# Eight-core decoder layer: second-FFN gate tiles in float32r and bf16 parts, weight splits ordered by lead time, statistics moved into the last jobs

## The chip, the cores and the metric

The kernel runs on the 8 cores of one Trainium2 chip, as one launch of the same program on every core with each core's own data. The metric is device time in microseconds of the slowest core. The profile below is of one execution, on that slowest core. Engines are TensorE (PE, its weight loads are PEld), VectorE (DVE), ScalarE (ACT), GpSimd (POOL) and SyncE (SP), which issues the weight loads.

## The reference

One layer of a decoder over a prompt of 1024 tokens and 8 sample tokens, in float32. What matters here:

```python
def ffn_half(x, g, wg, wu, wd):
    return x + 0.5 * swiglu(rms_norm(x, g), wg, wu, wd)   # silu(h @ wg) * (h @ wu) @ wd

x = ffn_half(x, g_ffn1, w1_gate, w1_up, w1_down)
u = rms_norm(x, g_mix)
qkv, z, qm, gates = split_proj(u, w_in)
a_out, b_out, c_out, states = mix_fn(qkv, z, qm)   # dilated attention, pooling, attention to 256 memory tokens
x = x + merge(a_out, b_out, c_out, gates, w_oa, w_ob, w_oc, w_out)
x = ffn_half(x, g_ffn2, w2_gate, w2_up, w2_down)
y = rms_norm(x, g_final)                           # model width 1024, FFN width 2816
```

The outputs are y and the new keys, values, pooling and memory states.

## The kernel before, in words

**Who does what.** Each core owns 130 token columns (`NOWN`: 128 prompt tokens, its sample token and a spare) and recomputes the first FFN for the 704 columns (`T`) that its attention reaches; no core waits for another. Activations are kept transposed: 128 features on the partitions, tokens along the columns, so that the width of 1024 is 8 blocks (`KD`) and the FFN width of 2816 is 22 (`FT`).

**The weight stream.** All weights come as 209 tiles of 128 x 1024 float32 (512 KB, eight blocks of 128 x 128) in a fixed order. SyncE issues the loads in that order; each tile goes to a slot given by a planner at build time, and a load waits until the tile that had the slot before is released, or, for the first tile of a slot that was other memory, for what had been there. `X_SLOT` is such a slot, over the memory of `x`: its first tile (75, used by job 9) is loaded once all eight features of the second norm have their low parts, and every later load stands behind it in SyncE's queue.

**Split tiles.** For wide matmuls a tile is used in parts: ScalarE copies it to float32r (`split_one`, "high"), VectorE subtracts that from the tile and keeps the rest in bf16 ("low", L1171), and for tiles of the memory/key stage and behind it ScalarE makes a bf16 copy of the high part (`top_one`, "top", L948). Activations are split alike. One block then takes a float32r matmul of the two high parts and bf16 matmuls for the corrections (weight low times activation top, weight top times activation low). Tiles that meet only the 130 own columns (`for_own`) aren't split: they are used in plain fp32, where one matmul shows as two instructions.

**Stages on TensorE**, with the profile's times: gate and up of the first FFN, feature by feature (0 to 342 us; per feature a gate take, an up take and the product on VectorE); its down product (344 to 509), which needs the hidden tiles in parts, high by ScalarE and low by VectorE (`hid_low`, a CAST and a subtraction); then 155 **jobs**, each of which fills one of four PSUM banks and is taken by VectorE: memory keys (jobs 0 to 3) and values (4 to 7, two tiles each), keys (8 to 15), queries, values, pooling input, memory queries, branch gates, branches, out (95 to 102, one per block of x), gate and up of the second FFN in turn (`gate2`, `up2`, 103 to 146) and its down product (`down2`, 147 to 154). Attention and the sums for the norms stand between jobs. The low parts of the first two hidden tiles (`hid_low(0)` and `hid_low(1)`) are made within the gate and up loop, beside its last two features; the others in the down loop.

**What sets the order around the change.** Each engine runs its instructions in the order written. Ahead of each job ScalarE and VectorE make the splits up to a tile that `fetches` gives (`FETCH_HIGH`, `FETCH_LOW`): as many tiles as have a free slot by then. Beside the takes of the memory jobs, four features of the second norm are finished: a sum into `ssum`, then the low part. `mix_stats` turns `ssum` into a mean after job 6; ScalarE takes the roots and VectorE a reciprocal over 128 x 704 (`rstd`) ahead of the take of job 8. In the out jobs ScalarE makes `u_own` (x times the norm's gain, in float32) and its square, from which the second FFN's statistics are made after the first gate job; the norm's scale is applied when a job is taken. At the end, eight matmuls on the squares of x give the last statistics, then come a root, a reciprocal and y = x times gain times scale, one block at a time.

## Time and profile before

| | |
|---|---|
| median of 3 runs | 898.11 us (897.52 to 901.3) |
| the profiled execution | 897.85 us, of which the slowest core's span is 896.0 |
| spans of the 8 cores | 886.2 to 896.0 us |
| mean granted TensorE clock of the 8 cores | 0.982 (slowest core) to 0.995 |
| TensorE busy, of the slowest core's span | 875.3 us (98%) |
| VectorE, ScalarE, GpSimd busy | 420.8 (47%), 243.9 (27%), 67.7 (8%) |
| moved from and to memory | 125.13 MB, mean 140 GB/s |

A timeline row gives start, duration, engine, line, operation, output and inputs, partitions x elements, the count of instructions that it groups, and in brackets the idle time ahead with what ended it. The granted clock is a share of full speed: 1.00 is 2.4 GHz, 0.50 is 1.2 GHz. Line numbers are those of the kernel before, unless said otherwise.

### The profile page before, as it was taken

Reading aid. Unit: us, or ns where it says so; the run is one execution under the profiler, and the core shown is the slowest. Engines: PE = TensorE matmul, PEld = TensorE weight load, DVE = VectorE, ACT = ScalarE, POOL = GpSimd, SP = SyncE. Lnnn points to the kernel's source line nnn. Section 1 sums busy time; section 2 is a strip of 40 time slices with the busy share of each in tenths; the row PEclk is TensorE's granted clock in tenths of the full one; section 3 lists DMA queues with packets and bytes.
Section 4 is the critical chain, followed back from the end, with each engine's and each line's share of the span. In section 5 each row is a group of like instructions: output and inputs, shape, how many; then the busy total and the mean of one; then the engine's idle time right before and its main releaser. Section 6 shows DMA issues by size and latency. Waiting matters only on the chain.

```text
span 896.0 us, 14314 instructions; the slowest of 8 cores (886.2 to 896.0 us)
## 1 busy us (share of the span) xinstructions
PE 875.3 (98%) x6288; PEld 712.1 (79%) x6288; DVE 420.8 (47%) x660; ACT 243.9 (27%) x341; POOL 67.7 (8%) x100
## 2 busy tenths in 40 slices
PE   8999999999999998999999978999999999999996
PEld 7777777777777776666677766888798999999996
DVE  6965444444444446666767885253424224211112
ACT  6522121212121213333335564063111221200010
POOL 0700000000000000000020000015252100000000
PEclk9999999999999999999999986999989999999999
DMA  8321122222222222222232215386755679899960
GB/s 248 112 72 56 62 72 72 71 71 71 71 72 71 73 74 66 71 71 71 71 119 94 91 51 194 104 251 222 241 165 178 236 244 314 261 303 330 319 227 25
DMA packets 50958, 125.13 MB, mean 140 GB/s; under 512 B 4363, under 2 KB 22939, under 8 KB 50607
## 3 DMA queue, kind: packets, MB, share of 16 engines
q1 hardware_dynamic: 47664, 112.31, 38.9%
q0 software_dynamic: 2944, 11.19, 4.0%
q10 hardware_dynamic: 288, 0.72, 0.4%
q8 instruction: 50, 0.82, 0.4%
q14 instruction: 12, 0.10, 0.0%
HBM read 119.29 MB, written 4.91 MB: 139 GB/s over the span
## 4 chain that ended last, share of the span: by engine, by line
PE 91%; DVE 4%; ACT 2%; DMA 2%; issue 1%; SPq 0%; DVEq 0%; ACTq 0%
PE ps L869 15%; PE ps L584 14%; PE ps L591 13%; PE ps L592 13%; PE ps L666 6%; PE ps L670 6%; PE ps L671 5%; PE ps L897 4%; PE ps L883 2%; PE ps L844 2%; PE ps L846 2%; PE ps L847 2%; PE ps L888 2%; DMA w_low_full<-in_w_stream 1%; PE ps L704 1%; PE ps L724 1%
## 5 line engine op out<-in xcount | busy, mean ns | idle before, releaser
L591 PE MATMUL ps<-u_half,w_low_half 128*128 128x352 bf16 (+4 forms) x768 | 230.6, 313 | 0.9 <-DVE u_half L1192 0.7
L592 PE MATMUL ps<-u_half,w_low_half 128*128 128x352 bf16 (+5 forms) x736 | 219.9, 312 | 0.0
L584 PE MATMUL ps<-u,w_high 128*128 128x352 f32 (+4 forms) x768 | 150.7, 337 | 0.1
L1171 DVE TENSOR_TENSOR w_low_half<-w_low_full,w_high 128x1024 bf16<-128x1024 f32 x81 | 106.0, 1311 | 67.2 <-ACT w_high L943 67.0
L584 PEld LDWEIGHTS ps<-u,w_high 128*128 128x128 f32 x768 | 123.9, 188 | 6.2 <-issue 0.8
L591 PEld LDWEIGHTS ps<-u_half,w_low_half 128*128 128x128 bf16 x768 | 75.0, 98 | 48.1 <-issue 1.9
L670 PE MATMUL ps<-u_half,w_low_half 128*128 128x352 bf16 x336 | 104.4, 318 | 0.0
L671 PE MATMUL ps<-u_half,w_low_half 128*128 128x352 bf16 x336 | 102.6, 313 | 0.0
L666 PE MATMUL ps<-u,w_high 128*128 128x352 f32 x336 | 101.2, 382 | 0.0
L943 ACT ACTIVATE w_high<-w_low_full 128x1024 fp32r<-128x1024 f32 x81 | 84.7, 1051 | 59.0 <-DMA w_low_full<-in_w_stream 59.0
L592 PEld LDWEIGHTS ps<-u_half,w_low_half 128*128 128x128 bf16 x736 | 72.2, 98 | 32.6
L869 PE MATMUL ps<-u_own,w_low_full 128*128 128x130 f32 x656 | 80.5, 281 | 0.0
L869 PEld LDWEIGHTS ps<-u_own,w_low_full 128*128 128x128 f32 x656 | 77.5, 195 | 2.5 <-issue 2.5
L1020 ACT ACTIVATE act_tmp<-act_tmp 128x704 f32<-128x704 f32 x22 | 17.4, 791 | 218.4 <-DVE act_tmp L1245 212.3
L666 PEld LDWEIGHTS ps<-u,w_high 128*128 128x128 f32 x336 | 57.0, 190 | 8.6
L670 PEld LDWEIGHTS ps<-u_half,w_low_half 128*128 128x128 bf16 x336 | 32.5, 97 | 29.7
L1176 DVE CAST w_low_half<-w_high 128x1024 bf16<-128x1024 f32 x64 | 48.6, 759 | 2.2
L1245 DVE TENSOR_TENSOR act_tmp<-ps,rstd 128x704 f32<-128x704 f32 x20 | 17.8, 891 | 64.8 <-PE ps L592 64.8
L1013 ACT ACTIVATE u<-hid_full 128x704 fp32r<-128x704 f32 x42 | 30.9, 782 | 59.9 <-PE ps L671 56.7
L671 PEld LDWEIGHTS ps<-u_half,w_low_half 128*128 128x128 bf16 x336 | 33.3, 99 | 8.6
L1226 DVE TENSOR_TENSOR u_half<-hid_full,u 128x704 bf16<-128x704 f32 x42 | 38.7, 920 | 0.0
L869 PE MATMUL ps<-u_own,hid_full 128*128 128x130 f32 x304 | 36.1, 274 | 0.0
(306 smaller groups left out, 1032.6 us busy)
## 6 DMA issues: line engine op xcount, KB each, us to landing
w_low_full<-in_w_stream SPq DMA_DIRECT2D x137, 512.0 KB, 4.2
hid_full<-in_w_stream SPq DMA_DIRECT2D x33, 512.0 KB, 6.9
u_full<-in_w_stream SPq DMA_DIRECT2D x18, 512.0 KB, 6.6
x_full<-in_w_stream SPq DMA_DIRECT2D x14, 512.0 KB, 5.7
gates_full<-in_w_stream SPq DMA_DIRECT2D x5, 512.0 KB, 4.0
x_full<-in_x SPq DMA_DIRECT2D x6, 352.0 KB, 9.9
out_k<-hid_full POOLq DMA_DIRECT2D x1, 1284.0 KB, 11.1
w_low_full<-in_w_stream SPq DMA_DIRECT2D x4, 256.0 KB, 8.5
```

The lines of the kernel that those rows point to most:

```text
L584: pe.matmul(out, w[0], act[:, k, 0, cols], start=first, stop=False)
L591: pe.matmul(out, w[1], act16[:, k, 1, cols], start=False, stop=False)
L592: return pe.matmul(out, w[2], act16[:, k, 0, cols], start=False, stop=last)
L666: pe.matmul(out, weight(t, 4 * e + b // 2)[0], hid_parts(first + e)[0][:, cols], start=n == 0 and e == 0, stop=False)
L670: pe.matmul(out, w[1], parts[:, 1, cols], start=False, stop=False)
L671: last = pe.matmul(out, w[2], parts[:, 0, cols], start=False, stop=n == FT // 2 - 1 and e == 1)
L869: last = pe.matmul(own_out, own_weight(job.tiles[0], k), u_own[:, k, :], start=k == 0, stop=k == KD - 1)
L897: last = pe.matmul(own_out, own_weight(t, (FT * at[0] + f) % KD), h2[:, f, :], start=f == 0, stop=f == FT - 1)
L943: act.activation(tile_high[SLOT[t]], tile_raw[SLOT[t]], ACT.Copy).then_inc(w_split_high, 1)
L1171: low = dve.tensor_tensor(tile_low[SLOT[t]], tile_raw[SLOT[t]], tile_high[SLOT[t]].bitcast(F32), ALU.subtract)
L1176: dve.tensor_copy(tile_high16[SLOT[t]], tile_high[SLOT[t]].bitcast(F32)).then_inc(w_split_low, 1)
L1226: dve.tensor_tensor(pair[:, 0, :], hid_f[:, e % FT, :], part.bitcast(F32), ALU.subtract).then_inc(hs_low, 1)
```

## The change

1. **Gate tiles of the second FFN** (22 of them) are split into float32r high and bf16 low parts. A gate job is now 8 float32r matmuls of 260 columns (the high part of x times gain, and its rest, side by side) and 8 bf16 matmuls of 130 columns (weight low times the bf16 copy of x times gain, `u2_top`); it has no bf16 copy of the weight. The take adds the two halves with a reduce ahead of the scaling. In the out jobs ScalarE makes `u2_high` and `u2_topped` beside `u_own` and the square, VectorE `u2_low`. Gate tiles can't use one of the slots (`K_SLOT`). Up tiles stay in fp32.
2. **Splits by lead time.** `fetches` no longer splits a tile as soon as its slot is free, but stops at 10 us (high) or 8 us (low and top) of planned job time ahead.
3. **Late features** of the second norm are finished beside jobs 0, 1, 3 and 5 rather than 0, 2, 4 and 6; the planner takes the X slot as free after job 5.
4. **hid_low** of the first two hidden tiles moves from behind the up take of features 20 and 21 to ahead of their gate take.
5. **The end**: the statistics of a block are made right after the next down job; ScalarE multiplies x by the last gain after each; y is two products of four blocks each, stored in two halves.

```diff
-def fetches(least):
+def fetches(least, lead):
...
         while t + 1 < NT:
+            if sum(job_time(JOBS[n]) for n in range(j, first_job[t + 1])) > lead:
+                break
             b = BEFORE[t + 1]
...
-FETCH_HIGH, FETCH_LOW = fetches(1), fetches(2)
+FETCH_HIGH, FETCH_LOW = fetches(1, 10.0), fetches(2, 8.0)
...
+def job_time(job):
+
+    if job.kind in ("mem_k", "mem_v", "z"):
+        return 3.9
+    if job.kind == "k":
+        return 3.9 * job.at[3] / 384
+    if job.kind == "v":
+        return 2.8
+    if job.kind == "branch":
+        return 0.22 * BRANCH_K[job.at[0]]
+    if job.kind == "down2":
+        return 4.9
+    return 0.3 if job.kind == "pool" else 1.8
...
+LATE_FEATURES = (0, 1, 3, 5)
...
-SLOT_AFTER = {X_SLOT: LAST_MEM - 1, M_SLOTS[0]: FILL + MEM_WEIGH, M_SLOTS[1]: FIRST["gate2"] - 1, M_SLOTS[2]: FIRST["gate2"] - 1,
+SLOT_AFTER = {X_SLOT: LATE_FEATURES[-1], M_SLOTS[0]: FILL + MEM_WEIGH, M_SLOTS[1]: FIRST["gate2"] - 1, M_SLOTS[2]: FIRST["gate2"] - 1,
...
+        if T_GU2 <= t < T_DOWN2 and (t - T_GU2) % 2 == 0:
+            free.remove(K_SLOT)
...
+                elif job.kind == "gate2":
+                    for k in range(KD):
+                        if at[0] == 0:
+                            pe.wait_ge(sem("u2_low"), k + 1)
+                            pe.wait_ge(sem("u2_topped"), k + 1)
+                        pe.matmul(ps[:, bank, 0:2 * NOWN], weight(job.tiles[0], k)[0],
+                                  u2_parts[:, k, :, :].rearrange("p s t -> p (s t)"), start=k == 0, stop=False)
+                    for k in range(KD):
+                        last = pe.matmul(own_out, weight(job.tiles[0], k)[1], u2_top[:, k, :], start=False,
+                                         stop=k == KD - 1)
-                elif job.kind in ("q", "qm", "gate", "gate2", "up2"):
+                elif job.kind in ("q", "qm", "gate", "up2"):
...
+                if job.kind == "down2" and at[0]:
+                    last_stat(at[0] - 1)
...
+                    act.activation(u2_parts[:, d, 0, :], x_own[:, d, :], ACT.Copy, scale=g_of(3, d)).then_inc(sem("u2_high"), 1)
                     act.activation(u_own[:, d, :], x_own[:, d, :], ACT.Copy, scale=g_of(3, d)).then_inc(sem("u_own_made"), 1)
+                    act.activation(u2_top[:, d, :], x_own[:, d, :], ACT.Copy, scale=g_of(3, d)).then_inc(sem("u2_topped"), 1)
...
+                if f >= FT - 2:
+                    hid_low(f - FT + 2)
                 b = 4 * (f % 2)
...
-                if f >= FT - 2:
-                    hid_low(f - FT + 2)
...
-                    dve.tensor_tensor(pair[:, f % 2, :], own_src, rstd[:, 0:NOWN], ALU.mult).then_inc(job_taken, 1)
+                    order.then_wait(dve.tensor_reduce(pair[:, 6 + f % 2, :], src[:, 0:2 * NOWN].rearrange("p (s t) -> p t s", s=2),
+                                                      AX_X, ALU.add))
+                    dve.tensor_tensor(pair[:, f % 2, :], pair[:, 6 + f % 2, :], rstd[:, 0:NOWN], ALU.mult
+                                      ).then_inc(job_taken, 1)
...
-                if j < LAST_MEM and j % 2 == 0:
-                    d = 4 + j // 2
+                if j in LATE_FEATURES:
+                    d = 4 + LATE_FEATURES.index(j)
...
-            for k in range(KD):
-                dve.scalar_tensor_tensor(y[:, k, :], x_own[:, k, :], g_of(4, k), rstd[:, 0:NOWN], ALU.mult, ALU.mult
-                                         ).then_inc(sem("y_made"), 1)
+            for half in range(2):
+                of = slice(KD // 2 * half, KD // 2 * (half + 1))
+                dve.wait_ge(sem("y_gained"), KD // 2 * (half + 1))
+                dve.tensor_tensor(y[:, of, :], y[:, of, :], rstd[:, 0:NOWN].unsqueeze(1).to_broadcast([P, KD // 2, NOWN]),
+                                  ALU.mult).then_inc(sem("y_made"), 1)
```

What this makes of the order at three places is shown in rows of the programs, each with the line, the operation, output and inputs, the shape, the semaphores that it waits for and a count.

VectorE at the last feature of the first FFN's gate and up loop, before. L1245 is the gate take, L1251 the up take, L1257 the product with silu, L1171 and L1176 split a weight tile, L1225 and L1226 are `hid_low(1)`:

```order
L1245 TENSOR_TENSOR act_tmp<-ps,rstd 128x704 [waits gate_done]
L1171 TENSOR_TENSOR w_low_half<-w_low_full,w_high 128x1024 [waits w_split_high]
L1176 CAST w_low_half<-w_high 128x1024 [waits dve_order]
L1251 TENSOR_TENSOR hid_full<-ps,rstd 128x704 [waits up_done]
L1225 CAST gates_half<-gates 128x704 [waits hs_high]
L1226 TENSOR_TENSOR gates_half<-hid_full,gates 128x704
L1257 TENSOR_TENSOR hid_full<-hid_full,act_tmp 128x704 [waits gu_taken,silu_done]
```

The same feature after, with L1304, L1310 and L1314 for the takes and the product and L1282, L1283 for `hid_low(1)`:

```order
L1282 CAST gates_half<-gates 128x704 [waits hs_high]
L1283 TENSOR_TENSOR gates_half<-hid_full,gates 128x704
L1304 TENSOR_TENSOR act_tmp<-ps,rstd 128x704 [waits gate_done]
L1228 TENSOR_TENSOR w_low_half<-w_low_full,w_high 128x1024 [waits w_split_high]
L1233 CAST w_low_half<-w_high 128x1024 [waits dve_order]
L1310 TENSOR_TENSOR hid_full<-ps,rstd 128x704 [waits up_done]
L1314 TENSOR_TENSOR hid_full<-hid_full,act_tmp 128x704 [waits gu_taken,silu_done]
```

The pair for the second hidden tile has moved from behind the up take to ahead of the gate take.

VectorE at the start of the memory jobs, before. L1171 are splits, L1400 and L1401 the reciprocals for the memory norm, L1419 takes of memory-key jobs, L1486, L1191 and L1192 one late feature:

```order
L1171 TENSOR_TENSOR w_low_half<-w_low_full,w_high 128x1024 [waits w_split_high] x3
L1400 RECIPROCAL gates_full<-gates_full 128x256 [waits mem_rooted]
L1401 RECIPROCAL small<-small 128x4
L1419 TENSOR_TENSOR hid_full<-ps,gates_full 128x256 [waits job_done,dve_order]
L1486 TENSOR_TENSOR ssum<-ssum,act_tmp 128x704 [waits x_summed,squared]
L1191 CAST u_half<-u 128x704 [waits u_high]
L1192 SCALAR_TENSOR_TENSOR u_half<-x_full,gain,u 128x704
L1419 TENSOR_TENSOR hid_full<-ps,gates_full 128x256 [waits job_done]
L1171 TENSOR_TENSOR gates_half<-gates_full,gates 128x1024 [waits w_split_high]
L1419 TENSOR_TENSOR hid_full<-ps,gates_full 128x256 [waits job_done]
```

The same place after (L1228 splits, L1463 and L1464 the reciprocals, L1482 takes, L1556, L1248 and L1249 a feature):

```order
L1228 TENSOR_TENSOR w_low_half<-w_low_full,w_high 128x1024 [waits w_split_high]
L1463 RECIPROCAL gates_full<-gates_full 128x256 [waits mem_rooted]
L1464 RECIPROCAL small<-small 128x4
L1482 TENSOR_TENSOR hid_full<-ps,gates_full 128x256 [waits job_done,dve_order]
L1556 TENSOR_TENSOR ssum<-ssum,act_tmp 128x704 [waits x_summed,squared]
L1248 CAST u_half<-u 128x704 [waits u_high]
L1249 SCALAR_TENSOR_TENSOR u_half<-x_full,gain,u 128x704
L1482 TENSOR_TENSOR hid_full<-ps,gates_full 128x256 [waits job_done]
L1556 TENSOR_TENSOR ssum<-ssum,act_tmp 128x704 [waits x_summed,squared]
L1248 CAST u_half<-u 128x704 [waits u_high]
L1249 SCALAR_TENSOR_TENSOR u_half<-x_full,gain,u 128x704
L1228 TENSOR_TENSOR w_low_half<-w_low_full,w_high 128x1024 [waits w_split_high] x2
```

The splits of tiles 70 and 71, which job 4 uses, have moved from ahead of the reciprocals to behind the first two takes and their features.

ScalarE in the last two out jobs and at the first gate job, after (L1206 to L1209 are the high part, `u_own`, the bf16 copy and the square of one block, L997 the high part of a weight tile, L1012 the load of the root's table, L1008 the root):

```order
L1012 ACT_TABLE_LOAD
L1012 ACTIVATE warm<-eps 128x1
L1206 ACTIVATE hid<-x_own,gain 128x130 [waits job_taken]
L1207 ACTIVATE u_own<-x_own,gain 128x130
L1208 ACTIVATE hid_half<-x_own,gain 128x130
L1209 ACTIVATE x_full<-x_own 128x130
L997 ACTIVATE w_high<-w_low_full 128x1024 [waits w_in1]
L1206 ACTIVATE hid<-x_own,gain 128x130 [waits job_taken]
L1207 ACTIVATE u_own<-x_own,gain 128x130
L1208 ACTIVATE hid_half<-x_own,gain 128x130
L1209 ACTIVATE x_full<-x_own 128x130
L1008 ACTIVATE rstd<-ps,eps 128x130 [waits meaned,stored]
```

Before, the same stretch held the table load, then `u_own` and the square of each block alone; the high part, the bf16 copy and the weight tile are new between them.

## Rows read from the trace of the kernel before

**Rows 1.** The page's head: span and instructions of the slowest core.

```profile
span 896.0 us, 14314 instructions; the slowest of 8 cores (886.2 to 896.0 us)
```

**Rows 2.** Windows: width, busy of PE PEld DVE ACT POOL, clock, DMA share, GB/s.

```profile
344.90:348.30 3.40, 3.40 (x13) 2.08 (x12) 3.37 (x6) 2.42 (x3) 0.00 (x0) 0.50 0.00 1
529.20:536.00 6.80, 5.49 (x24) 4.08 (x24) 3.79 (x8) 1.57 (x2) 0.00 (x0) 0.50 0.00 0
800.00:820.00 20.00, 20.00 (x181) 20.00 (x180) 3.37 (x12) 1.87 (x6) 0.00 (x0) 1.00 1.01 331
```

**Rows 3.** Timelines of PE and DVE at the hand-over to the first down product.

```profile
344.11 0.56 PE L666 MATMUL ps<-gates,w_high 128*128 128x352 f32 x2 [2.27 <-issue]
...
334.52 0.89 DVE L1245 TENSOR_TENSOR act_tmp<-ps,rstd 128x704 f32<-128x704 f32 x1 [2.57 <-PE ps L592]
...
342.69 0.52 DVE L1225 CAST gates_half<-gates 128x704 bf16<-128x704 f32 x1
343.12 0.89 DVE L1226 TENSOR_TENSOR gates_half<-hid_full,gates 128x704 bf16<-128x704 f32 x1
```

**Rows 4.** Timeline of PE, jobs 4 to 11.

```profile
521.16 1.19 PE L844 MATMUL ps<-w_high,hid 128*128 128x256 f32 x8
...
522.20 0.28 PE L846 MATMUL ps<-w_low_half,hid_half 128*128 128x256 bf16 x1
...
523.88 1.20 PE L844 MATMUL ps<-w_high,hid 128*128 128x256 f32 x8
...
529.97 1.19 PE L844 MATMUL ps<-gates,hid 128*128 128x256 f32 x4 [3.13 <-ACT w_low_half L948]
...
554.91 2.90 PE L584 MATMUL ps<-u,x 128*128 128x384 f32 x8 [4.25 <-ACT x_half L948]
...
565.26 1.70 PE L584 MATMUL ps<-u,w_high 128*128 128x386 f32 x8
```

**Rows 5.** Timeline of DVE in the memory and key jobs.

```profile
518.76 1.75 DVE L1400 RECIPROCAL gates_full<-gates_full 128x256 f32<-128x256 f32 x1
...
520.57 0.42 DVE L1419 TENSOR_TENSOR hid_full<-ps,gates_full 128x256 f32<-128x256 f32 x1
...
523.01 0.42 DVE L1419 TENSOR_TENSOR hid_full<-ps,gates_full 128x256 f32<-128x256 f32 x1
...
552.83 4.53 DVE L1411 RECIPROCAL rstd<-rstd 128x704 f32<-128x704 f32 x1
```

**Rows 6.** Timelines of ACT and SP in the same stage.

```profile
515.24 0.26 ACT L1057 ACTIVATE small<-ps,eps 128x4 f32<-128x4 f32 x1
...
538.10 0.33 SPq L557 DMA_DIRECT2D x_full<-in_w_stream  x1
...
545.40 1.06 ACT L943 ACTIVATE x<-x_full 128x1024 fp32r<-128x1024 f32 x1 [14.63 <-DMA x_full<-in_w_stream]
```

**Rows 7.** Timeline of PE: matmuls of one column, then of 130 columns, in fp32.

```profile
726.24 1.84 PE L806 MATMUL ps<-s_turned,u_full 128*128 128x1 f32 x16
...
767.42 1.95 PE L869 MATMUL ps<-u_own,w_low_full 128*128 128x130 f32 x16
769.21 1.95 PE L931 MATMUL ps<-x_full,mean 128*128 128x130 f32 x16
```

**Rows 8.** The page's costliest groups: x count, busy us, mean ns, idle before.

```profile
L1171 DVE TENSOR_TENSOR w_low_half<-w_low_full,w_high 128x1024 bf16<-128x1024 f32 x81 | 106.0, 1311 | 67.2 <-ACT w_high L943 67.0
...
L591 PEld LDWEIGHTS ps<-u_half,w_low_half 128*128 128x128 bf16 x768 | 75.0, 98 | 48.1 <-issue 1.9
...
L869 PEld LDWEIGHTS ps<-u_own,w_low_full 128*128 128x128 f32 x656 | 77.5, 195 | 2.5 <-issue 2.5
```

**Rows 9.** Timeline of ACT in the out jobs.

```profile
764.99 1.28 ACT L958 ACT_TABLE_LOAD   x1
```

**Rows 10.** Timelines of PE and DVE at the end.

```profile
887.36 1.95 PE L936 MATMUL ps<-x_full,mean 128*128 128x130 f32 x16
...
890.75 2.21 DVE L1515 SCALAR_TENSOR_TENSOR x_full<-x_own,gain,rstd 128x130 f32<-128x130 f32 x8
```

More of the change, by code:

```diff
@@ L177, in jobs @@
     return out
+BRANCH_K = (NPOOL, 2, MH)
 JOBS = jobs()
@@ L255, in for_own, with in_parts, is_split @@
     return T_Q <= t < T_V or t >= T_QM
+def in_parts(t):
+    return T_GU2 <= t < T_DOWN2 and (t - T_GU2) % 2 == 0
+def is_split(t):
+    return not for_own(t) or in_parts(t)
 def split_count(t):
-    return sum(not for_own(n) for n in range(t + 1))
-def fetches(least):
+    return sum(is_split(n) for n in range(t + 1))
+def job_time(job):
[11 more added lines that the diff above has]
+def fetches(least, lead):
     out = []
+    first_job = {}
+    for j, job in enumerate(JOBS):
+        for t in job.tiles:
+            first_job.setdefault(t, j)
     for j, job in enumerate(JOBS):
@@ L502, in until @@
                 while self.n <= min(t, NT - 1):
-                    if not for_own(self.n):
+                    if is_split(self.n):
                         self.one(self.n)
@@ L575, in ready @@
             def ready(t):
-                if for_own(t):
+                if not is_split(t):
                     pe.wait_ge(w_in[SLOT[t]], 16 * (USES[t] + 1))
@@ L808, in mem_weigh, with last_stat @@
                 last.then_inc(sem("sm_weighed"), 1)
+            def last_stat(k):
+                pe.wait_ge(sem("squared2"), KD + k + 1)
+                return pe.matmul(ps[:, 5, 0:NOWN], mean[:, :], sq2[:, k, :], start=k == 0, stop=k == KD - 1)
             for j, job in enumerate(JOBS):
@@ L932, in _ @@
                     last.then_inc(sem("meaned"), 1)
-            for k in range(KD):
-                pe.wait_ge(sem("squared2"), KD + k + 1)
-                last = pe.matmul(ps[:, 5, 0:NOWN], mean[:, :], sq2[:, k, :], start=k == 0, stop=k == KD - 1)
-            last.then_inc(sem("meaned"), 1)
+            last_stat(KD - 1).then_inc(sem("meaned"), 1)
         @block.scalar
```

30 lines of the change are left out of this document (22 added, 8 removed).

## The prediction

> **What bounds the kernel now.** I read the page's head first: the slowest core, core 4, spans 896.0 us [rows 1] of a profiled execution of 897.85 us, 0.26 us under the median of the three runs (898.11). The sum below is made against 897.85; a difference of 0.5% (4.5 us) is about the least that a measurement of this kernel tells from no change. TensorE is busy 98% of the span, so nothing that another engine saves counts unless TensorE waits for it or its own work shrinks. The second view is the windows, for the granted clock: it is 1.00 nearly everywhere, but 0.50 (the 1.2 GHz level) in stretches that each begin shortly after an idle time of TensorE: one of 3.4 us from 344.9 and one of 6.8 from 529.2 [rows 2], with two more like the second up to 560. Work at half clock takes twice as long, so such a stretch costs up to 1.7 or 3.4 us beside the idle time ahead of it. Third, the timelines around those places: they are the hand-over from gate/up to down in the first FFN and the memory/key stage; in the second FFN TensorE simply streams fp32 matmuls, and the weight stream runs at a DMA share of 1.01 [rows 2]. The change touches all of these, and the end.
>
> **A. The hand-over at 342 us (hid_low moved).** TensorE idles 2.27 us before the first down matmul at 344.11. VectorE's timeline tells why: the low part of the second hidden tile is made by a CAST at 342.69 and a TENSOR_TENSOR from 343.12 [rows 3], which stand behind the last up take. The change puts that pair at the start of feature 20 and 21, ahead of the gate take. Its cover there is the idle time of 2.57 us that VectorE has before the gate take at 334.52 [rows 3]; the pair takes 0.43 + 0.89 = 1.3 us, so it costs nothing, and were that cover gone it would delay the gate take by at most 1.3 us, which VectorE gives back in the idle time ahead of its next take. What is late next? The next two hidden tiles are needed one weight tile later, some 7 us on; their pairs follow 1.3 us earlier than before, which leaves them about 1 us. The idle time goes (2.27) and I expect the half clock behind it to go (1.7): **-4.0**. Bounds: -2.3 if the slow stretch comes anyway, -4.0.
>
> **B. The memory/key stage (splits by lead time, late features moved, X tile earlier).** Before, TensorE starts job 4 without a wait at 521.16, idles 3.13 us before 529.97 behind the bf16 top copy of ScalarE and 4.25 us before 554.91 behind the same copy of the X tile, and reaches job 11 at 565.26 [rows 4]. The X tile's load is issued at 538.10, once the last feature's low part is done, and ScalarE takes it up at 545.40 [rows 6]: 7.3 us from issue to use. TensorE gets it 9.5 us after that, since copies of later tiles and the roots are in front.
>
> After, by the new order on VectorE: one split, the reciprocals, then take 0 and take 1 with a feature behind each, and only then the two splits of tiles 70 and 71 that job 4 needs. A take with its feature takes 2.44 us (520.57 to 523.01 [rows 5]). The roots of ScalarE end at 515.5 [rows 6]; the reciprocals (518.76 to 520.57 [rows 5]) bring take 0 to 517.3, two features end at 522.2, the first split (1.2 to 1.3 [rows 8]) ends at 523.4 and its top copy (about as long as a split's copy, 1.06 [rows 6]) at 524.5. Job 4, on TensorE at 521.16 before, starts near 524.6 and waits another 0.6 for tile 71: a **new stall** of about 4.0 us, where before there was none. Jobs 4 and 5 take 2.72 each (521.16 to 523.88 [rows 4]); they end at 530.7, the last feature's low part 2.8 us later, so X is issued at 533.6 instead of 538.10: 4.5 earlier. ScalarE now has only one split and one top copy in front of job 9, so job 9 starts 3.6 us after the landing (1.06 + 1.2 + 1.06 and hand-overs) instead of 9.5. But the reciprocal of rstd, 4.53 us of VectorE [rows 5], now stands ahead of the split of tile 77, which job 11 needs: landing + 3.5 (X parts), + 1.5 (roots, small), + 1.1 + 1.2 (split of tile 76), + 0.5, + 4.5 (reciprocal), + 1.1 (own columns, take 8), + 1.2 + 1.0 (split and top of tile 77) = 15.5 us. Job 11 stood 19.9 us after the landing before: 4.4 earlier. Together 8.9 us earlier, less what the clock takes: jobs 4 and 5 follow a stall and so does job 11; half clock costs 1.7 to 3.4 after each, 3.4 to 6.8 in all. Middle: **-3.8**. Bounds: -8.9 (no half clock) and 0 (the new stalls are a few us longer, below).
>
> **C. Gate tiles of the second FFN.** 22 jobs of 16 fp32 instructions in 1.79 us (767.42 to 769.21 [rows 7]) become 8 f32r matmuls of 260 columns and 8 bf16 ones of 130. For f32r the nearest row is the memory job: eight of 256 columns from 521.16 to 522.20 [rows 4], 130 ns each; 260 columns by the same ratio 132, eight 1.06. Its sixteen bf16 of 256 columns take 522.20 to 523.88, 105 ns each. For 130 columns there is no row. Lower bound: in proportion to columns, 53 ns. Upper bounds: the bf16 weight load is recorded at 98 ns [rows 8], and if it can't hide under a short matmul a pair costs that. The fp32 loads are recorded at 195 ns [rows 8], yet sixteen fp32 matmuls of a single column take 1.84 us at 726.24 [rows 7], at most 115 ns each: a load takes no more than 0.59 of what it is recorded at. By that ratio a bf16 load is at most 58 ns, near the streaming time, so I take 55: 0.44. A gate job is then 1.50 and saves 0.29; over 21 jobs -6.1. At 98 ns it is 1.84, and loses 0.05 a job (+1.1).
>
> The Trainium skill, page "TensorE: Matmul & The Clock Gate", section "Back-to-back issue gap", speaks against my 55: it gives about 81 ns for each of a stream of load and matmul pairs with 128 columns. By it, as an estimate, a gate job is 1.71 us, saves 0.08, and the whole part gives 1.7 instead of 6.1. No run here shows a stream of 130 columns in bf16, so that is open.
>
> What it adds elsewhere: 22 splits of VectorE (1.2 to 1.3 each [rows 8]) and ScalarE (1.06 each), one per 3.3 us, beside engines that in this stretch are busy 3.37 and 1.87 us of 20 [rows 2]: hidden. Takes grow by one reduce of about 0.4 us; the four banks cover it. In the out stage ScalarE has four instructions per column block instead of two (0.3 to 0.4 each), three splits and the table load of 1.28 us at 764.99 [rows 9]. Its queue is full from the sixth block on: by adding up the order, the last top part is ready at 770.7, and the first gate job, which before ended at 769.21, ends near 771.4: **+2.2**, and +1.7 if half clock follows. In all -6.1 + 2.2 + 1.7 = **-2.2** (bounds -6 and +5). Loads: 331 GB/s [rows 2] is 1.58 us for a tile of 512 KB, and a gate/up pair will want one per (1.50 + 1.79) / 2 = 1.65: the stream still keeps up, barely.
>
> **D. The end.** Before, eight statistics run from 887.36, the eight products of y take from 890.75 for 2.21 us [rows 10], and the store follows. After, six of the statistics (0.22 each) stand ahead of the last down job and push it to 888.7; add, square and the last statistic are now in line behind it, so the root starts about 1.0 later; two products of 520 columns (0.89 for 704 columns [rows 3], so 0.66 each) instead of 2.21 save 0.9, and the second half of the store is smaller. **-0.1**; bounds +0.8 and -1.
>
> **Sum.** 897.85 - 4.0 - 3.8 - 2.2 - 0.1 = **887.8 us**.
>
> **Rivals.** *R1, gates not cheaper.* The bf16 pairs cost 98 ns, as the recorded load has it: part C is +1.1 + 3.9 = +5.0, the sum 895.0. For it: every bf16 matmul in the trace stands in a stream whose spacing of 105 ns is above 98, so none shows a load being hidden by less. Against: the fp32 load, recorded at 195 and passed every 115 or less. Half of the way (76 ns, near the page's figure): 0.12 a job, 891.
>
> *R2, the middle keeps its gain.* The slow stretches after the new stalls don't come, or fall into time in which TensorE would wait anyway (jobs 9 and 10 stand ahead of a stall): part B is -8.9, the sum 882.7.
>
> *R3, the middle gives nothing.* VectorE's features run later than I add up, job 4 stalls 6 us and more, and each stall brings 3.4 us: part B is about 0, the sum 891.6. With R1 it would be within 0.5% of before.
>
> *R4, the weight stream becomes the bound (slower).* The second FFN has 66 tiles in a row at a DMA share of 1.01. If the splits, which read and write the same memory as the transfers, or the slot that gate tiles may no longer use slow the stream, TensorE runs at the stream's pace: each 0.1 us per tile costs 6.6 us. It decides once a tile takes 1.65 us; at 1.95 us (269 GB/s) the 66 tiles lose 20 and the time is 907.6, at 1.87 it passes +0.5%. For it: share 1.01, no reserve. Against: 331 GB/s is met now, and nothing in the load order changes but slots.
>
> **How the numbers follow.** Chances: the forecast 0.5, R2 0.13, R1 0.17, R3 0.13, R4 0.07. Faster by over 0.5% (under 893.6) are the forecast, R2, most of R3 and half of R1: 0.80; the other half of R1 and the mixtures lie within 0.5%: 0.14; slower: 0.06. The range reaches from R2 (881.5) to R1 (895.0); the likeliest case alone from 884 to 892.
>
> **What would show it.** A: no idle time of TensorE at the first down matmul and clock 1.00 behind it. B: job 4 idle about 4 us, X issued 5 us sooner relative to the stage's start, a stall before job 11 behind the low split of tile 77. C: a gate job of 1.50 us between two up jobs of 1.79, bf16 spacing near 55 ns, and a wait for ScalarE inside the first. D: the store issued about as long after the last down job as before. It is wrong if gate jobs take 1.8, if TensorE waits for loads in the second FFN, or if the slow stretches after the stalls are longer than 6.8 us.

## The result, and the profile after

The changed kernel takes 0.9857 of the time before (95% interval 0.9831 to 0.9884, undisturbed runs of both): some 885.9 us against a median of 898.75, 12.8 us less. The forecast was 887.8, 10.1 less than the profiled execution. Runs in which a die stood at a lower clock than the other are left out of this and all ratios below. The profiled execution took 884.66 us; its slowest core is now core 3.

The page's head, after:

```profile
span 882.9 us, 14416 instructions; the slowest of 8 cores (876.6 to 882.9 us)
PE 863.8 (98%) x6288; PEld 701.2 (79%) x6288; DVE 456.0 (52%) x706; ACT 272.8 (31%) x387; POOL 67.1 (8%) x100
```

Against [rows 1] the slowest core has lost 13.1 us. VectorE and ScalarE have more to do, TensorE less. The cores reach their first down matmul at times that differ by some us from run to run, so the sharpest comparison is stage by stage. This table takes the first matmul of each stage from the traces, and means over the eight cores (us):

| stage | before | after | e1 | e2 | e3 | e4 | e10 | e11 |
|---|---|---|---|---|---|---|---|---|
| start to first down matmul | 344.9 | 342.4 | 346.5 | 343.3 | 343.8 | 343.4 | 342.9 | 342.2 |
| down matmul to job 0 | 164.9 | 163.7 | 164.8 | 163.7 | 163.7 | 163.7 | 163.7 | 163.7 |
| job 0 to job 11 | 52.9 | 48.6 | 48.1 | 53.0 | 49.0 | 48.5 | 47.1 | 41.7 |
| job 11 to first gate job | 199.8 | 200.1 | 200.2 | 201.2 | 200.2 | 199.5 | 200.5 | 200.4 |
| gate and up, second FFN | 80.6 | 77.3 | 77.5 | 77.7 | 80.6 | 77.7 | 77.7 | 74.6 |
| second down product to end | 48.1 | 47.8 | 47.8 | 47.8 | 47.8 | 48.1 | 47.8 | 47.8 |

Means fall by 11.2 us. The first row carries the variation of the start; in the fifth and sixth the cores of a run differ only by the half-clock stretches that they meet. The slowest cores differ by 13.1 us, of which 2.5 lie between job 11 and the first gate job (202.2 on core 4 before, 199.7 on core 3 after), where the means don't fall: that much depends on which core is the slowest.

**The hand-over.** Windows of the changed kernel (columns as in [rows 2]):

```profile
343.40:347.00 3.60, 3.60 (x26) 2.51 (x24) 3.09 (x4) 1.48 (x2) 0.00 (x0) 1.00 0.36 138
522.40:529.20 6.80, 5.63 (x26) 4.65 (x27) 5.16 (x8) 6.38 (x7) 0.00 (x0) 0.50 0.01 2
800.00:820.00 20.00, 20.00 (x200) 19.72 (x200) 13.30 (x25) 7.83 (x13) 0.00 (x0) 1.00 1.01 311
```

and its timelines there, of TensorE and VectorE:

```profile
343.45 0.61 PE L707 MATMUL ps<-gates,w_high 128*128 128x352 f32 x2
...
332.71 0.52 DVE L1282 CAST gates_half<-gates 128x704 bf16<-128x704 f32 x1
333.15 0.89 DVE L1283 TENSOR_TENSOR gates_half<-hid_full,gates 128x704 bf16<-128x704 f32 x1
336.41 0.89 DVE L1304 TENSOR_TENSOR act_tmp<-ps,rstd 128x704 f32<-128x704 f32 x1 [2.37 <-PE ps L633]
```

The first down matmul carries no idle time, where [rows 3] has 2.27, and the clock behind it is 1.00. The pair of `hid_low` sits in the idle time ahead of the gate take, which still ends with 2.37 us to spare.

**The memory/key stage.** TensorE, then VectorE, then SyncE and ScalarE of core 3, where job 0 starts at 507.13:

```profile
523.57 2.05 PE L889 MATMUL ps<-w_high,hid 128*128 128x256 f32 x8 [4.41 <-ACT w_low_half L1002]
...
535.62 2.41 PE L731 MATMUL ps<-mean,ssum 128*128 128x2 f32 x22
...
546.31 1.71 PE L625 MATMUL ps<-u,x 128*128 128x384 f32 x8
...
557.45 1.64 PE L625 MATMUL ps<-u,w_high 128*128 128x386 f32 x8 [2.77 <-ACT w_low_half L1002]
```

```profile
519.98 2.36 DVE L1228 TENSOR_TENSOR w_low_half<-w_low_full,w_high 128x1024 bf16<-128x1024 f32 x2
...
549.42 4.53 DVE L1474 RECIPROCAL rstd<-rstd 128x704 f32<-128x704 f32 x1
...
554.99 1.22 DVE L1228 TENSOR_TENSOR w_low_half<-w_low_full,w_high 128x1024 bf16<-128x1024 f32 x1
```

```profile
534.54 0.33 SPq L596 DMA_DIRECT2D x_full<-in_w_stream  x1
...
542.23 1.06 ACT L997 ACTIVATE x<-x_full 128x1024 fp32r<-128x1024 f32 x1 [5.49 <-DMA x_full<-in_w_stream]
```

Both new stalls are where the prediction put them: 4.41 us at job 4, behind the top copy of a tile whose split VectorE begins only at 519.98, and 2.77 at job 11, behind the split of tile 77, which waits for the reciprocal of 4.53 us. The waits at jobs 6 and 9 of [rows 4] are gone. One more half-clock stretch stands between the two stalls, behind no idle time: on every core the clock falls to 0.50 for 3.4 us, on core 3 at 539.4, shortly after the 22 matmuls of two columns at 535.62 (the sums of `mix_stats`). The mean clock of this window is 0.75:

```profile
536.00:542.90 6.90, 6.90 (x47) 6.06 (x47) 0.04 (x1) 1.41 (x2) 0.00 (x0) 0.75 0.99 255
```

**The first gate jobs.** TensorE, then ScalarE (L913 is the float32r, L916 the bf16 part of a gate job, L924 an up job):

```profile
757.15 1.45 PE L913 MATMUL ps<-hid,w_high 128*128 128x260 f32 x7
760.27 0.36 PE L913 MATMUL ps<-hid,w_high 128*128 128x260 f32 x1 [1.68 <-ACT hid_half L1208]
...
766.15 1.20 PE L913 MATMUL ps<-hid,w_high 128*128 128x260 f32 x8
767.19 0.64 PE L916 MATMUL ps<-hid_half,w_low_half 128*128 128x130 bf16 x8
767.67 2.00 PE L924 MATMUL ps<-u_own,w_low_full 128*128 128x130 f32 x16
769.43 1.19 PE L913 MATMUL ps<-hid,w_high 128*128 128x260 f32 x8
```

```profile
755.71 1.28 ACT L1012 ACT_TABLE_LOAD   x1
...
758.20 1.04 ACT L997 ACTIVATE w_high<-w_low_full 128x1024 fp32r<-128x1024 f32 x1
...
759.74 0.39 ACT L1208 ACTIVATE hid_half<-x_own,gain 128x130 bf16<-128x130 f32 x1
```

Eight float32r matmuls take 1.04 us (766.15 to 767.19), eight bf16 ones 0.48: **60 ns each**. A gate job is 1.52 us, an up job 1.76. The last matmul of the first gate job waits 1.68 us for the last bf16 copy, which stands behind a table load and a weight split on ScalarE.

**The end**, TensorE and VectorE:

```profile
877.00 0.49 PE L854 MATMUL ps<-x_full,mean 128*128 128x130 f32 x2 [0.84 <-ACT x_full L1218]
...
878.93 1.31 DVE L1587 TENSOR_TENSOR x_full<-x_full,rstd 128x520 f32<-128x520 f32 x2
```

The two products take 1.31 us against 2.21 in [rows 10].

### The profile page after: what moved, and what is told of

Same layout as the page of the kernel before. It is cut to its first block, busy times and chain, and to the rows that moved or that the text cites. A ratio compares the mean times of both kernels' runs of the same rounds, so it can differ in the third digit from the quotient of the medians.

```text
span 882.9 us, 14416 instructions; the slowest of 8 cores (876.6 to 882.9 us)
## 1 busy us (share of the span) xinstructions
PE 863.8 (98%) x6288; PEld 701.2 (79%) x6288; DVE 456.0 (52%) x706; ACT 272.8 (31%) x387; POOL 67.1 (8%) x100
## 4 chain that ended last, share of the span: by engine, by line
PE 88%; DVE 5%; ACT 3%; DMA 2%; SPq 1%; issue 1%; DVEq 0%; ACTq 0%
PE ps L625 14%; PE ps L632 13%; PE ps L633 12%; PE ps L924 12%; PE ps L707 6%; PE ps L711 6%; PE ps L712 5%; PE ps L952 4%; PE ps L913 2%; PE ps L938 2%; PE ps L889 2%; PE ps L891 2%; PE ps L892 2%; DMA x_full<-in_x 1%; PE ps L916 1%; PE ps L745 1%
## 5 line engine op out<-in xcount | busy, mean ns | idle before, releaser
L1228 DVE TENSOR_TENSOR w_low_half<-w_low_full,w_high 128x1024 bf16<-128x1024 f32 x92 | 117.4, 1278 | 78.2 <-ACT w_high L997 78.2
L997 ACT ACTIVATE w_high<-w_low_full 128x1024 fp32r<-128x1024 f32 x92 | 96.3, 1050 | 71.3 <-DMA w_low_full<-in_w_stream 71.3
L924 PE MATMUL ps<-u_own,w_low_full 128*128 128x130 f32 x480 | 60.5, 282 | 0.0
L924 PEld LDWEIGHTS ps<-u_own,w_low_full 128*128 128x128 f32 x480 | 57.2, 195 | 2.5 <-issue 2.5
L1304 DVE TENSOR_TENSOR act_tmp<-ps,rstd 128x704 f32<-128x704 f32 x20 | 17.8, 891 | 63.4 <-PE ps L633 63.4
L1283 DVE TENSOR_TENSOR u_half<-hid_full,u 128x704 bf16<-128x704 f32 x42 | 38.6, 920 | 0.0
L1310 DVE TENSOR_TENSOR hid_full<-ps,rstd 128x704 f32<-128x704 f32 x20 | 17.7, 885 | 35.2 <-PE ps L633 35.2
```

Source lines behind the costliest of these rows:

```text
L924: last = pe.matmul(own_out, own_weight(job.tiles[0], k), u_own[:, k, :], start=k == 0, stop=k == KD - 1)
L997: act.activation(tile_high[SLOT[t]], tile_raw[SLOT[t]], ACT.Copy).then_inc(w_split_high, 1)
L1228: low = dve.tensor_tensor(tile_low[SLOT[t]], tile_raw[SLOT[t]], tile_high[SLOT[t]].bitcast(F32), ALU.subtract)
L1283: dve.tensor_tensor(pair[:, 0, :], hid_f[:, e % FT, :], part.bitcast(F32), ALU.subtract).then_inc(hs_low, 1)
```

## The experiments

Differences to the changed kernel are those of two ratios to before, 0.1% being 0.9 us; their intervals add to some 4 us either way, so the stage table is the finer instrument.

### Four parts undone, one at a time

**e1, `hid_low` back.**

```diff
-                if f >= FT - 2:
-                    hid_low(f - FT + 2)
                 b = 4 * (f % 2)
...
                                   ALU.mult).then_inc(sem("gu_taken"), 1)
+                if f >= FT - 2:
+                    hid_low(f - FT + 2)
```

> The changed kernel with hid_low of the first two hidden tiles put back behind the up take. Theory (the prediction's part A): the idle time of about 2.3 us at the first down matmul and 3.4 us of half clock behind it (1.7 us) come back: 2.3 to 4.0 us slower than the changed kernel, which stands at 0.9857 of before (about 885.3 us), so 887.5 to 889.5, ratio 0.988 to 0.990. Rival: the hand-over was hidden anyway (the next low parts wait as long): no more than 0.5 us, ratio 0.986.

Measured: 0.9911 (0.9895 to 0.9927), 4.9 us slower than the changed kernel. TensorE's timeline at the first down matmul, on the slowest core:

```profile
349.67 0.40 PE L707 MATMUL ps<-gates,w_high 128*128 128x352 f32 x1 [2.26 <-issue]
```

The same 2.26 us are back, and on five of eight cores the down product takes 165.3 us or more instead of 163.7. The theory holds, though the ratio is a little above the expected range. (In the profiled execution the slowest core, core 1, also waits 4.59 us for a weight split at 29.9 us, where no other core waits over 2; that this is the reason is not shown.)

**e2, order and late features of the memory stage back.**

```diff
-LATE_FEATURES = (0, 1, 3, 5)
+LATE_FEATURES = (0, 2, 4, 6)
...
-            if sum(job_time(JOBS[n]) for n in range(j, first_job[t + 1])) > lead:
+            if t + 1 >= T_GATE and sum(job_time(JOBS[n]) for n in range(j, first_job[t + 1])) > lead:
```

> The changed kernel with splits of the tiles ahead of the branch gates ordered as before (as soon as a slot is free) and the late features back at jobs 0, 2, 4 and 6; the gate tiles keep their lead times. Theory (part B): the wait at job 4 goes, those at jobs 6 and 9 and the three half-clock stretches come back, X is loaded some 4 us later: 4 to 7 us slower than the changed kernel, 889 to 892, ratio 0.990 to 0.994. Rival: the new stalls of 4.4 and 2.8 us take back what the order gave: within 1 us, ratio 0.985 to 0.987.

Measured: 0.9934 (0.9917 to 0.9950), 6.9 us slower. The stage from job 0 to job 11 is 53.0 us again, as before. The X tile's load is issued 27.6 us after job 0 on the mean of the cores, which is 1.0 us later than in the changed kernel, not the 4 that were expected. The stage's waits on TensorE, on core 5:

```profile
529.08 0.71 PE L889 MATMUL ps<-gates,hid 128*128 128x256 f32 x4 [3.13 <-ACT w_low_half L1002]
535.14 1.42 PE L646 MATMUL ps<-ssum,mean 128*128 128x352 f32 x4 [1.47 <-DVE ssum L1556]
552.32 2.90 PE L625 MATMUL ps<-u,x 128*128 128x384 f32 x8 [4.93 <-ACT x_half L1002]
```

**e3, gate tiles back to fp32.** The bf16 and float32r matmuls, the extra copies of ScalarE and `u2_low` are gone, `gate2` is again a job like `up2`:

```diff
-    return T_GU2 <= t < T_DOWN2 and (t - T_GU2) % 2 == 0
+    return False
...
-                elif job.kind in ("q", "qm", "gate", "up2"):
+                elif job.kind in ("q", "qm", "gate", "gate2", "up2"):
...
```

> The changed kernel with the second FFN's gate tiles back in fp32, all else kept. Theory (part C): gate jobs take 1.79 us instead of 1.51, and the wait in the first gate job (1.7 us, on most cores with a half-clock stretch) goes: 2.6 to 4.4 us slower, 888 to 890, ratio 0.989 to 0.991. Rival: the second FFN is bound by the weight stream, so the shorter jobs gave nothing and only the wait counts: 1.7 to 3.4 us faster than the changed kernel, 882 to 883.6, ratio 0.982 to 0.984.

Measured: 0.9893 (0.9877 to 0.9909), 3.2 us slower; the stage is 80.6 us on all eight cores, 77.3 on the mean with the parts. The theory holds, the rival (the stream binds) doesn't.

**e4, the end back.**

```diff
-                if job.kind == "down2" and at[0]:
-                    last_stat(at[0] - 1)
...
-            last_stat(KD - 1).then_inc(sem("meaned"), 1)
+            for k in range(KD):
+                last = last_stat(k)
+            last.then_inc(sem("meaned"), 1)
...
```

> The changed kernel with the end as before: eight statistics after the last down job, eight products, one store. Theory (part D, about 0.1 us): within 0.5 us of the changed kernel, ratio 0.985 to 0.987. Rival: the shorter products and the halved store are worth their 0.9 us and the moved statistics cost nothing: 1 us slower, ratio 0.987.

Measured: 0.9873 (0.9852 to 0.9894), 1.4 us slower, less than the intervals can tell from nothing. The stage decides: 48.1 us against 47.8, so part D is worth 0.3.

### The waits that the change makes

**e10, the lead limit alone undone** (the second edit of e2, without the first).

> The changed kernel with the splits ahead of the branch gates ordered as before (as soon as a slot is free), but the late features at jobs 0, 1, 3 and 5 and the X tile's slot as in the change. Theory: part B's gain comes from the earlier features, which let the X tile load sooner, while the lead limit only made the two new stalls: the waits at jobs 4 and 11 are gone, and it is as fast as the changed kernel or up to 5 us faster, ratio 0.980 to 0.986 where the changed kernel stands at 0.986. Rival: the lead limit gives the gain, since splits without it stand ahead of features and takes: 3 us slower or more, ratio 0.989 to 0.994.

Measured: 0.9852 (0.9832 to 0.9871): the same as the changed kernel. Waits on TensorE, on core 1:

```profile
529.81 0.94 PE L889 MATMUL ps<-gates,hid 128*128 128x256 f32 x4 [4.41 <-ACT w_low_half L1002]
546.71 2.50 PE L625 MATMUL ps<-u,x 128*128 128x384 f32 x8 [1.99 <-ACT x_half L1002]
```

The waits at jobs 4 and 11 are gone, but the 4.41 us have moved to job 6, and on five of the eight cores some 2 more stand at job 9. Against e2, from which it differs by the earlier features alone, the stage is 5.9 us shorter; 2.4 of this is the X tile's issue, at 25.2 us after job 0 rather than 27.6. So part B's gain is that of the earlier features; the lead limit moved a stall and gave nothing in this stage (48.6 us with it, 47.1 without). The lead limit with the features in their old places was not run.

**e5, e6, e7, e8: the changed kernel again, and two reorderings**, on another chip, on which before took 928.27 us.

> The changed kernel itself, once more, beside the three that follow. All theories: the ratio of the first measurement, 0.9857 (0.983 to 0.988), about 885.3 us.

Measured: 0.9814 (0.9794 to 0.9833), against 0.9857 on the first chip; the two intervals just touch. The likely reason is the clock, below.

e6 alters ScalarE's order in the out jobs:

```diff
-                splits.until(FETCH_HIGH[j])
+                if j != FIRST["gate2"] - 1:
+                    splits.until(FETCH_HIGH[j])
...
-                if j in (FIRST["gate2"] - 2, FIRST["down2"] + 1):
+                if j in (FIRST["out"] + 1, FIRST["down2"] + 1):
...
                     act.activation(u2_parts[:, d, 0, :], x_own[:, d, :], ACT.Copy, scale=g_of(3, d)).then_inc(sem("u2_high"), 1)
-                    act.activation(u_own[:, d, :], x_own[:, d, :], ACT.Copy, scale=g_of(3, d)).then_inc(sem("u_own_made"), 1)
                     act.activation(u2_top[:, d, :], x_own[:, d, :], ACT.Copy, scale=g_of(3, d)).then_inc(sem("u2_topped"), 1)
                     act.activation(sq2[:, d, :], x_own[:, d, :], ACT.Square).then_inc(sem("squared2"), 1)
+                    act.activation(u_own[:, d, :], x_own[:, d, :], ACT.Copy, scale=g_of(3, d)).then_inc(sem("u_own_made"), 1)
                     if d == KD - 1:
+                        splits.until(FETCH_HIGH[j])
```

> The changed kernel with ScalarE's order in the out jobs altered: the table for the root is loaded in the second out job, each block's bf16 copy comes right behind its high part, and the last weight split comes behind the last block. Theory (part C: the wait in the first gate job is ScalarE's queue): the idle time of 1.7 us there falls under 0.5 and with it the half clock behind it on most cores: 1.3 to 3.4 us faster than the changed kernel, ratio 0.982 to 0.984. Rival: something else, such as the low parts or the arrival of the gate tile, ends that wait: idle time stays above 1.2 us, ratio 0.9855 or more.

Measured: 0.9845 (0.9801 to 0.9888), too wide to tell from e5's. The wait in the first gate job falls to 0.14 us in the trace, but there it had been only 0.90 on the slowest core of e5, where an out job takes 2.14 us rather than 1.79 and so leaves ScalarE more time. Undecided by time; the stage table of e11 decides.

e7 gives five tiles more lead (its expectation says seven, and names the five); `no_later` raises the list from the named job on to the named tile:

```diff
-FETCH_HIGH, FETCH_LOW = fetches(1, 10.0), fetches(2, 8.0)
+FETCH_HIGH = no_later(fetches(1, 10.0), {0: T_MEMV + 1, 2: T_MEMV + 3, 8: T_K + 3})
+FETCH_LOW = no_later(fetches(2, 8.0), {0: T_MEMV, 1: T_MEMV + 1, 3: T_MEMV + 3, 8: T_K + 3})
...
-            splits.until(T_MEMK + 3)
+            splits.until(T_MEMV)
             tops.until(T_MEMK + 3)
```

> The changed kernel with more lead for seven tiles: the high part of tile 70 ahead of the memory roots and its low part ahead of the reciprocals, tile 71 behind the first late feature, 72 and 73 ahead of the third, and tile 77 ahead of the large reciprocal. Theory (part B: the two new stalls are splits that stand too late on VectorE): the idle times of 4.4 us at job 4 and 2.8 at job 11 fall under 1 us each, X is loaded 3 us earlier, some half clock goes: 5 to 9 us faster than the changed kernel, 876 to 880, ratio 0.976 to 0.980. Rival: VectorE is full in that stage, so the stalls only move to jobs 6 and 9 and the half clock with them: less than 2 us faster, ratio 0.984 to 0.986.

Measured: 0.9762 (0.9737 to 0.9786), 0.0052 or 4.8 us under e5, just below the 5 to 9 that the theory asked. On cores 0 to 3 the stage from job 0 to job 11 falls from 49.6 us in e5 to 41.6. TensorE's two longest waits that are left there, at jobs 4 and 6 of core 6, are short (1.07 and 1.03 us on cores 0 to 5):

```profile
522.38 1.32 PE L897 MATMUL ps<-w_high,hid 128*128 128x256 f32 x8 [0.71 <-ACT w_low_half L1010]
...
529.08 0.71 PE L897 MATMUL ps<-gates,hid 128*128 128x256 f32 x4 [0.54 <-DVE hid_full L1493]
```

> The changed kernel with both reorderings. Theory: the two stand in different stages and add up: 7 to 12 us faster than the changed kernel, 873 to 878, ratio 0.972 to 0.978. Rival: as for each alone, ratio 0.982 to 0.985.

e8, both reorderings, measured 0.9791 (0.9710 to 0.9872): an interval too wide to tell. e11 is the same kernel once more.

> The kernel with both reorderings once more, since its interval was wide. Theory: where before is near 898 us, the middle gives 7 us as it did between its marks (from the first memory job to job 11) and the out jobs 1.5 to 3: 874 to 878, ratio 0.973 to 0.978. Rival: the out order gives nothing and the middle 4 to 5: 880 to 882, ratio 0.980 to 0.982.

e11, on a chip where before took 899.05, measured 0.9748 (0.9731 to 0.9765): some 9.8 us faster than the changed kernel, 875.7 us at the median, **the fastest kernel of this study**. In the stage table job 0 to job 11 falls from 48.6 to 41.7 us, and gate and up to 74.6 on every core: the wait is 0.18 us, and the half-clock stretch behind it is gone. The X tile is now issued 22.2 us after job 0, on every core. TensorE's first gate job in e11:

```profile
752.02 0.39 PE L921 MATMUL ps<-hid,w_high 128*128 128x260 f32 x1 [0.18 <-DVE hid L1456]
```

### How near the second FFN is to its next bound

**e9, the corrections left out** (the product lacks the weights' low parts).

```diff
-                        pe.matmul(ps[:, bank, 0:2 * NOWN], weight(job.tiles[0], k)[0],
-                                  u2_parts[:, k, :, :].rearrange("p s t -> p (s t)"), start=k == 0, stop=False)
-                    for k in range(KD):
-                        last = pe.matmul(own_out, weight(job.tiles[0], k)[1], u2_top[:, k, :], start=False,
-                                         stop=k == KD - 1)
+                        last = pe.matmul(ps[:, bank, 0:2 * NOWN], weight(job.tiles[0], k)[0],
+                                  u2_parts[:, k, :, :].rearrange("p s t -> p (s t)"), start=k == 0, stop=k == KD - 1)
```

> The changed kernel without the eight bf16 matmuls of each gate job of the second FFN: the weights' low parts are left out of the product, all splits are still made. Theory of rival R4 in mild form: the weight stream has no reserve. In the changed kernel it moved 308 GB/s at a DMA share of 1.00, 1.70 us for a tile, while TensorE takes one per 1.64 and lives on tiles that landed 8 to 10 us ahead; gate jobs of 1.03 us want a tile per 1.40, 13 us more than the stream gives over 44 tiles, so the lead runs out and TensorE waits for loads: 3 to 7 us faster than the changed kernel, ratio 0.978 to 0.983 on a chip where that stands at 0.986. Other theory: the share of 1.00 is only requests that wait for each other, the stream goes faster when asked: all of 22 x 0.48 = 10.6 us, ratio 0.974, no waits for loads.

Measured: 0.9793 (0.9773 to 0.9813), 5.8 us faster. The time is what the first theory asked, its mechanism is not what the trace shows. TensorE, VectorE and ScalarE of one pair of a gate and an up job, on core 2 (here L913 is the gate job, L1541 and L1543 its take, L1212 silu, L994 the high part of a weight tile and L1225 its low part):

```profile
802.52 1.22 PE L913 MATMUL ps<-hid,w_high 128*128 128x260 f32 x8 [0.21 <-DVE act_tmp L1543]
...
805.75 1.21 PE L913 MATMUL ps<-hid,w_high 128*128 128x260 f32 x8 [0.21 <-DVE act_tmp L1543]
```

```profile
802.18 0.29 DVE L1543 TENSOR_TENSOR act_tmp<-act_tmp,rstd 128x130 f32<-128x130 f32 x1
...
803.80 1.22 DVE L1225 TENSOR_TENSOR w_low_half<-w_low_full,w_high 128x1024 bf16<-128x1024 f32 x1 [0.59 <-ACT w_high L994]
804.94 0.42 DVE L1541 TENSOR_REDUCE act_tmp<-ps 128x130 f32<-128x260 f32 x1
805.40 0.29 DVE L1543 TENSOR_TENSOR act_tmp<-act_tmp,rstd 128x130 f32<-128x130 f32 x1
```

```profile
802.50 0.31 ACT L1212 ACTIVATE act_tmp<-act_tmp 128x130 f32<-128x130 f32 x1 [1.96 <-DVE act_tmp L1543]
802.72 1.04 ACT L994 ACTIVATE w_high<-w_low_full 128x1024 fp32r<-128x1024 f32 x1
```

Follow it round: the take ends at 802.47, silu at 802.8, ScalarE's copy of a later tile at 803.8, VectorE's subtraction from it at 805.0, then the next take, which ends 3.22 us after the first. VectorE and ScalarE aren't busy all the time (13.6 and 7.6 of 20 us from 785 on); each waits for the other in turn, and TensorE waits for a bank. No load is late: the copy starts with no wait for one, and none of TensorE's waits in the second FFN is for one. The loop is read off the rows here; e12 tests it.

**e12, the same with the subtraction one pair later**, so that it doesn't wait for the copy just made:

```diff
+LATE_LOW = fetches(2, 4.5)
+FETCH_LOW = [low if j < FIRST["gate2"] else max(late, FETCH_LOW[FIRST["gate2"] - 1])
+             for j, (low, late) in enumerate(zip(FETCH_LOW, LATE_LOW))]
```

> As the kernel without corrections (the weights' low parts are left out of the gate jobs of the second FFN), but VectorE's subtraction of each gate tile comes one gate/up pair later than there, so that it no longer waits for the copy that ScalarE made right before it. There a pair took 3.22 us though TensorE needs 2.79, with TensorE waiting 0.2 us for VectorE's take. Theory L (a loop: take, silu on ScalarE, copy of the next tile behind it, subtraction, next take: 3.2 us around, whatever TensorE does): the loop is open, pairs go toward 2.8 us until the tiles that landed ahead are used up, 3 to 8 us faster than the kernel without corrections, ratio 0.970 to 0.976 on a chip where before is near 898. Theory S (the weight stream at 308 to 325 GB/s is the bound, 1.61 to 1.70 us for a tile): pairs stay at 3.2 us or more and now wait for loads: within 1.5 us of it, ratio 0.978 to 0.981.

Measured: 0.9765 (0.9751 to 0.9780), between the two, with an interval that reaches into that of e9. The stage tells them apart: gate and up take 66.4 to 70.2 us on cores 2 to 7, where e9 has 72.7 on the mean. The trace of core 6 shows both theories in turn:

```profile
804.80 1.20 PE L916 MATMUL ps<-hid,w_high 128*128 128x260 f32 x8
...
807.55 0.61 PE L916 MATMUL ps<-hid,w_high 128*128 128x260 f32 x3
...
820.05 1.20 PE L916 MATMUL ps<-hid 128*128 128x260 f32 x8 [1.27 <-DVE hid_half L1228]
```

```profile
801.72 0.31 ACT L1215 ACTIVATE act_tmp<-act_tmp 128x130 f32<-128x130 f32 x1 [1.49 <-DVE act_tmp L1546]
803.54 1.06 ACT L997 ACTIVATE w_high<-w_low_full 128x1024 fp32r<-128x1024 f32 x1 [1.51 <-DMA w_low_full<-in_w_stream]
```

With the loop open, pairs take 2.75 us (804.80 to 807.55). That outruns the stream: from 803.54 on ScalarE waits for loads, and by 820 so does TensorE, through the split. If the loop is as long in the changed kernel, which no run shows directly, its pair of 3.28 us (766.15 to 769.43) stands 0.06 above it. Its tile per 1.64 us is at the pace of the stream (311 GB/s is 1.69 us a tile), carried by tiles that landed ahead.

## Why the prediction was right, and where its steps were off

The time came out 1.9 us under the forecast, inside its own range of 884 to 892. By stages the four parts gave 3.7, 4.3, 3.3 and 0.3 us on the mean of the cores, where 4.0, 3.8, 2.2 and 0.1 were forecast. That the whole came so near is in part luck: B's term is the middle of a wide range whose half clock then fell elsewhere, and the slowest core's 2.5 us between job 11 and the first gate job are in no part of the sum. (The range names R2 by 881.5, while its own sum gives 882.7.)

**A (-4.0).** Right: the first two rows of the table fall by 2.5 and 1.2 us, 3.7 together, and e1 brings them back. The half clock behind the idle time stood on six of the eight cores before, so on the mean it costs less than the 1.7 us charged.

**B (-3.8).** The sum is close, its parts aren't. Both new stalls came, with 4.41 us at job 4 (4.0 forecast) and 2.77 at job 11. From the X tile's copy at 542.23 to job 11 pass 15.2 us, where 15.5 were added up. But the sign "X issued 5 us sooner relative to the stage's start" failed: from job 0 to that issue 28.7 us pass on the slowest core before and 27.4 after: 1.3 less (0.9 on the mean of the cores), where 4.5 were added up. The stall was 0.4 us longer, and jobs 4 and 5 took 5.14 and 2.94 us (523.57, 528.71 and 531.65) instead of 2.72 each, since the clock behind the stall was 0.50.

The half clock, charged with 3.4 to 6.8 us behind jobs 4 and 11, came in other places than the prediction said. Behind job 4 it lasted 6.8 us on core 3 and on two more, 3.4 on five. Behind job 11 it came on two cores, not on core 3. And a third stretch, which the sum doesn't count, came on all eight behind the two-column matmuls: not every stretch follows an idle time, as the prediction had read from [rows 2]. In all, the time at half clock from job 0 to job 11 fell from 13.7 to 8.1 us on the mean of the cores. The stage gave 4.3 us on that mean, 6.7 on core 4, which had been the slowest and had the longest stage before (55.9 us), and 5.6 from the slowest core before to the slowest after. And the gain was put down to the order of splits as much as to the features; e10 shows that the features give it without the lead limit.

**C (-2.2).** Right in its parts: a gate job of 1.52 us (1.50), 60 ns for a bf16 matmul (55 taken, bounds 53 and 98), the wait behind ScalarE's queue (1.68, forecast 2.2), half clock behind it on five of eight cores. The stage gave 3.3, 1.1 more: the wait was 0.5 us shorter, and the half clock, which missed three cores, cost 0.6 less on the mean. (A pair of a gate and an up job takes 3.28 us, where 1.50 and 1.79 were added up.)

R1, by which a bf16 pair costs 98 ns, fell. The Trainium skill, page "TensorE: Matmul & The Clock Gate", section "Back-to-back issue gap", gives about 81 ns for each of a sustained stream of weight load and matmul with 128 columns. This stream of 130 columns does not agree: it shows 60 ns, and the measurement decides.

**The other rivals.** R2, by which no half clock follows the new stalls (-8.9), and R3, by which the stage gives nothing, both fell: it gave 4.3. R4 did not come about: TensorE shows no wait for a load in the second FFN. That "the stream still keeps up, barely" was right, but beside the stream there is the loop of e9, which the prediction didn't see, since it had summed up each engine's busy time and called the splits hidden. They are hidden, by some 0.06 us a pair if the loop is as long here as in e9.

**D (-0.1).** 0.3 by the stage; the two products took 1.31 us, as forecast.

## What to carry to other kernels

Adding up an engine's queue in program order, with durations from the trace, gave the stall at job 4, the way from the X tile to job 11 and the wait in the first gate job to within about half a microsecond. What it did not give is where the clock falls, and with it the time of the X tile's issue. Busy shares did not show the bound of e9, which runs round two engines: where a take waits for work whose input waits for the last take, follow the loop once and compare its length with the pace of the engine that matters. And a planner's lead limit should count the work that stands ahead on VectorE, not only job time on TensorE: five tiles given more lead were worth another half a percent (e7).

## What the runs showed of the hardware

Chips differ. On the one of e5 to e8 the granted clock in the second FFN was 0.81 on core 7, the slowest of e5, and 0.86 on core 0, where it is 1.00 above. Window and timeline of core 7 in e5:

```profile
800.00:820.00 20.00, 20.00 (x171) 19.76 (x169) 11.39 (x23) 6.29 (x10) 0.00 (x0) 0.81 0.94 288
```

```profile
802.21 1.34 PE L913 MATMUL ps<-hid,w_high 128*128 128x260 f32 x8
803.38 0.72 PE L916 MATMUL ps<-hid_half,w_low_half 128*128 128x130 bf16 x8
803.92 2.38 PE L924 MATMUL ps<-u_own,w_low_full 128*128 128x130 f32 x16
806.04 1.33 PE L913 MATMUL ps<-hid,w_high 128*128 128x260 f32 x8
```

There an fp32 job takes 2.12 us (803.92 to 806.04) and a job in parts 1.71, so each gate job saves 0.41 instead of 0.24. Over 22 jobs that is an estimated 3.7 us on this core, which is most of what e5 gains beyond the first chip; the kernel before has no trace on that chip.

The Trainium skill, page "TensorE: Matmul & The Clock Gate", section "Seeing it yourself", states a limit of 13/16 of the clock (0.81) on a die once three of its cores run dense matmuls. The window of core 7 in e5 agrees with it, and the 0.86 of core 0 lies between that and full speed; the rows of the other chip, with the same kernel on all eight cores, show 1.00 in that stage, and there the measurement decides.

A stall of TensorE doesn't always bring a half-clock stretch. In the changed kernel four cores wait 2.6 to 2.9 us at job 11, and the clock falls behind it on two of them (0 and 4) and not on the others (3 and 7); behind the 1.68 us at the first gate job it falls on five of eight. Nor does a stretch need a stall: the one behind the two-column matmuls follows no idle time, on all eight cores. In e10 no stretch stands there, and in e11 it does on four of eight, so these runs give no rule for it.
